# Raw float32 weight tiles as the stationary operand in the projections of this core's tokens

### Which function is being tuned?

```python
a = rmsnorm(h, norm_mix[i])
hq, hf, hi, hg, aq, ak, av = jnp.split(a @ w_in[i], split_idx, axis=-1)
y_hg = hgrn2_mixer(hq, hf, hi, hg, lb_all[i], hg_norm[i])   # gated linear recurrence, 8 heads of 128
y_att = chunk_attention(aq, ak, av, rel_bias[i])            # 8 heads of 128, chunks of 64 tokens
h = h + jnp.concatenate([y_hg, y_att], axis=-1) @ w_out[i]
h = h + conv_ffn(rmsnorm(h, norm_ffn[i]), w_up[i], conv_w[i], conv_b[i], w_down[i])  # 2048 -> 2 x 5632 -> 2048
gate = jax.nn.sigmoid(rmsnorm(h, norm_ple[i]) @ w_ple_gate[i])
h = h + gate * (p[i] @ w_ple_proj[i])                       # 256 -> 2048
return rmsnorm(h, final_norm)
```

### What was edited?

All projections but keys and forget leave the high and low parts. The raw float32 weight tile of 128 x 128 is stationary and 66 or 64 token columns move in float32, four matmuls for each 128 x 512 of weights, so results lie channels by tokens. The transpositions go. RMS factors are applied across the free axis, and sums of squares are taken by matmuls with a matrix of ones. The out projection is done in two row halves, attention ("OA") and recurrence ("OB"); two column chunks of "OA" come between value steps. The convolution's additions move from GpSimd to VectorE, and the result is stored channels by tokens.

```diff
...
-for _kind, _count, _halves in [
-        ("O", DC, KT // 2),
-        ("U", 2 * UC, KT // 2),
-        ("D", DC, FFT // 2),
-        ("G", DC, KT // 2)]:
-    for _c in range(_count):
+    if _step in (5, 6):
+        OF += [("OA", _step - 5, _k) for _k in range(4)]
+for _kind, _first, _count, _halves in [
+        ("OA", 2, DC, KT // 4),
+        ("OB", 0, DC, KT // 4),
+        ("U", 0, 2 * UC, KT // 2),
+        ("D", 0, DC, FFT // 2),
+        ("G", 0, DC, KT // 2)]:
+    for _c in range(_first, _count):
         OF += [(_kind, _c, _k) for _k in range(_halves)]
...
-WHOLE = {_half for _half in OF if _half[0] in ("AV", "IV")}
-
-WHOLE |= {("G", 0, 5), ("G", 1, 5), ("G", 2, 3), ("G", 2, 6), ("G", 3, 0), ("G", 3, 2)}
-SPLIT_HALVES = [_n for _n in range(HALVES) if OF[_n] not in WHOLE]
+SPLIT_HALVES = [_n for _n in range(HALVES) if OF[_n][0] in ("K", "F", "XA", "XR")]
...
+            pool.wait_ge(gain_in, 16)
+            for i in range(4):
+                for part in (2 * i, 2 * i + 1):
+                    pool.wait_ge(x_in[part], 16)
+                nc.gpsimd.tensor_tensor(own_x[:, 4 * i:4 * i + 4, :], xs[:, 4 * i:4 * i + 4, S - T:S],
+                                        over_tokens(gain[:, 0, 4 * i:4 * i + 4], T), ALU.mult).then_inc(own_x_ready, 1)
...
-            def copy_own(i, kind, c):
-
-                act.wait_ge(half_done, LAST[kind, c] + 1)
-                if i == 0:
-                    act.wait_ge(tok_ready, 1)
-                if i >= 2:
-                    act.wait_ge(own_turned, i - 1)
-                nc.scalar.activation(own_tok[i % 2][0:T, :], bank[2 + i % 2][0:T, :], ACT.Copy,
-                                     scale=tok_rstd[0:T, ST:ST + 1]).then_inc(own_copied, 1)
...
+            def square_h(r, c):
+
+                i = DC * r + c
+                first = HALO if r else 0
+                act.wait_ge(h_ready, DC + i + 1)
+                if i >= 2:
+                    act.wait_ge(h_summed, i - 1)
+                nc.scalar.activation(h_sq[i % 2][:, :, first:T], h[:, 4 * c:4 * c + 4, first:T],
+                                     ACT.Square).then_inc(h_squared, 1)
...
+            def scale_own(i, kind, c):
+
+                dve.wait_ge(half_done, LAST[kind, c] + 1)
+                if kind == "AQ":
+                    dst = aq[:, GH * c:GH * c + GH, :]
+                elif kind == "RQ":
+                    dve.wait_ge(q_zeroed, 1)
+                    dst = qg[c][:].rearrange("p (h t) -> p h t", t=P)[:, :, Q0:P]
+                else:
+                    dst = gate[:, GH * c:GH * c + GH, :]
+                nc.vector.tensor_tensor(dst, channel_tiles(bank[2 + i % 2], T), over_tiles(rstd[:, S - T:S], T),
+                                        ALU.mult).then_inc(own_scaled, 1)
...
+            def scale_u(j):
+
+                dve.wait_ge(half_done, LAST["U", j] + 1)
+                dve.wait_ge(h_factored, 1)
+                if j >= 2:
+                    dve.wait_ge(last_tap, j - 1)
+                nc.vector.tensor_tensor(u_sb[j % 2][:], channel_tiles(out_bank("U", j), T), over_tiles(h_rstd[:], T),
+                                        ALU.mult).then_inc(u_scaled, 1)
...
-            def own_columns(n, k, out, x_hi, x_lo, t0, t1, tiles, ready=None):
+            def own_tokens(n, k, out, tokens, x, tiles, at=0, clear=True, close=True):
 
                 for kk in range(2):
                     kt = 2 * k + kk
-                    if ready is not None:
-                        pe.wait_ge(ready[0], ready[1] + kt // 4 + 1)
-                    hi, lo = parts(n, kk, S)
-                    nc.tensor.matmul(out, x_hi[:, kt, t0:t1], hi, start=kt == 0, stop=False)
-                    nc.tensor.matmul(out, x_lo[:, kt, t0:t1], hi, start=False, stop=False)
-                    mm = nc.tensor.matmul(out, x_hi[:, kt, t0:t1], lo, start=False, stop=kt == tiles - 1)
-                return mm
-
-            def paired_columns(n, k, out, both, tiles, ready):
-
-
-                for kk in range(2):
-                    kt = 2 * k + kk
-                    if ready is not None:
-                        pe.wait_ge(ready[0], ready[1] + kt // 4 + 1)
-                    hi, lo = parts(n, kk, S)
-
-                    if kt < tiles - 1:
-                        nc.tensor.matmul(out[:], both[:, kt, :], hi, start=kt == 0, stop=False)
-                    mm = nc.tensor.matmul(out[0:OWN, :], both[:, kt, 0:OWN], lo, start=False, stop=False)
-                    if kt == tiles - 1:
-                        mm = nc.tensor.matmul(out[:], both[:, kt, :], hi, start=False, stop=True)
-                return mm
-
-            def whole_columns(n, k, out, both, ready):
-
-                for kk in range(2):
-                    kt = 2 * k + kk
-                    if ready is not None:
-                        pe.wait_ge(ready[0], ready[1] + kt // 4 + 1)
-                    mm = nc.tensor.matmul(out[:], both[:, kt, :].bitcast(F32), raw(n)[:, kk * S:(kk + 1) * S],
-                                          start=kt == 0, stop=False)
+                    for m in range(4):
+                        mm = nc.tensor.matmul(out[:, at + m * tokens:at + (m + 1) * tokens],
+                                              raw(n)[:, kk * S + m * P:kk * S + (m + 1) * P], x(kt),
+                                              start=clear and kt == 0 and m == 0, stop=close and kt == tiles - 1 and m == 3)
...
+                    mm = own_tokens(n, k, bank[2 + s % 2], T, lambda kt: own_x[:, kt, :], KT)
...
+                elif kind == "OA":
+                    if k % 2 == 0:
+                        pe.wait_ge(y_att, k // 2 + 1)
+                    if i >= 2 and k == 0:
+                        pe.wait_ge(h_ready, i - 1)
+                    mm = own_tokens(n, k, out_bank(kind, i), T, lambda kt: y[:, kt, :], HEADS)
...
+                    mm = own_tokens(n, k, out_bank(kind, i), T, lambda kt: n_f[:, kt, :], KT)
                 elif kind == "D":
-                    mm = paired_columns(n, k, bank[4 + i], f_both, FFT, (fl_ready, 0) if i == 0 else None)
+                    if i == 0 and k % 2 == 0:
+                        pe.wait_ge(f_ready, k // 2 + 1)
+                    if i >= 2 and k == 0:
+                        pe.wait_ge(h_ready, 2 * DC + i - 1)
+                    mm = own_tokens(n, k, out_bank(kind, i), OWN,
+                                    lambda kt: f_own[:, 4 * (UC - 1 - kt // 4) + kt % 4, :], FFT)
...
+            def sum_h(r, c):
+
+                i = DC * r + c
+                first = HALO if r else 0
+                pe.wait_ge(h_squared, i + 1)
                 for k in range(4):
-                    kt = 4 * c + k
-                    mm = nc.tensor.transpose(bank[4 + c][:, k * tokens:(k + 1) * tokens],
-                                             h[0:tokens, kt * P:(kt + 1) * P], ident[0:tokens, 0:tokens])
-                mm.then_inc(h_turned, 1)
-
-            def sort_tokens():
-
-                pe.wait_ge(h_squared, DC)
-                pe.wait_ge(order_ready, 1)
-                nc.tensor.matmul(bank[4][0:T, S - DC:S], halo_first[0:T, :], ssq[0:T, 0, :], start=True,
-                                 stop=True).then_inc(h_sorted, 1)
-
-            def turn_u(j):
-
-                pe.wait_ge(u_copied, j + 1)
-
-                pe.wait_ge(*((last_tap, j - 1) if j >= 2 else (h_ready, 2 + j + 1)))
-                for k in range(4):
-                    mm = nc.tensor.transpose(bank[2 + j % 2][:, k * T:(k + 1) * T], u_tok[j % 2][0:T, k * P:(k + 1) * P],
-                                             ident[0:T, 0:T])
-                mm.then_inc(u_turned, 1)
+                    mm = nc.tensor.matmul(bank[(6, 2, 3)[r]][:, first:T], ones[:], h_sq[i % 2][:, k, first:T],
+                                          start=c == 0 and k == 0, stop=c == DC - 1 and k == 3)
+                mm.then_inc(h_summed, 1)
...
```

More of the change, by code:

```diff
@@ L53 @@
 GH = 4
-SQUARES = 6
+UW = 2048
+HW = UW // 2
+SQUARES = 4
 WARM = 13
@@ L132 @@
 for _h in range(HEADS):
[L133 removed]
+    SC_AT.append(max([LAST["K", _h] + 2, LAST["AQ", _h // GH] + 2] + [x + 2 for x in SC_AT[-1:]]))
     KEYS_AT.append(max([LAST["K", _h] + 1, NORM_AT + 4] + [x + 1 for x in SC_AT[_h - 2:_h - 1] if _h >= 2]))
@@ L138 @@
 HIST_AT = [LEVEL_AT[1][-1] + 1, LEVEL_AT[1][-1] + 3]
+OWN_AT = [max(LAST[_part] + 1, SC_AT[-1] + 2 if _part[0] == "RQ" else 0) for _part in OWN_PARTS]
 LB_AT = LAST["K", 0] + 10
@@ L154, with split_at @@
 FIRST_FREE = [0] * RING + [LAST["IV", 3] + 1] * 2 + [LAST["XR", 0] + 1] * 2 + [LAST["F", HEADS - 1] + 1] * 4
-FIRST_FREE += [HIST_AT[1] + 3] * 2 + [HIST_AT[1] + 1] * 2 + [LAST["IV", 2] + 1, LAST["XA", 0] + 1, HIST_AT[1] + 1]
-LAST_HELD = [HALVES] * (RING + PAIRS) + [LAST["U", 0]] * 2 + [HALVES] * 2 + [LAST["U", 14], LAST["U", 6], FIRST["O", 0]]
+FIRST_FREE += [LAST["XR", 0] + 1] * 2 + [HIST_AT[1] + 1] * 4 + [LAST["XA", 0] + 1] * 2 + [LAST["IV", 3] + 1]
+LAST_HELD = [HALVES] * 23 + [LAST["U", 17], LAST["U", 1]]
```

(166 more changed lines are left out.)

513 lines of the change are left out of this document (143 added, 370 removed).

### Where does the old version spend its time?

One profiled execution on the slowest core, in us unless ns is written; L12 is line 12 of the kernel. 1 busy time (PEld: TensorE's weight loads), 2 busy tenths in 40 slices (PEclk: granted clock), 3 DMA queues, 4 the chain that ended last, 5 costly groups with the idle time before them and its releaser, 6 DMA issues.

```text
span 931.1 us, 11775 instructions; the slowest of 8 cores (927.0 to 931.1 us)
## 1 busy us (share of the span) xinstructions
PE 883.2 (95%) x4514; PEld 622.7 (67%) x4514; DVE 677.1 (73%) x796; ACT 576.1 (62%) x758; POOL 97.5 (10%) x76
## 2 busy tenths in 40 slices
PE   7999999999999999999899999999999989998784
PEld 6765677777889999999565555565656644454342
DVE  4776666676664432221799899999999999998885
ACT  5764446555322122321687888888888887886765
POOL 0000000000000000000000133332333340000011
PEclk9999999999999999999999999999999999999998
DMA  8995545465228338755999999999999999999993
GB/s 262 319 298 189 180 181 183 179 225 190 86 88 271 137 136 260 284 184 180 323 342 344 343 337 339 342 339 334 342 347 334 336 340 347 333 339 345 345 329 104
DMA packets 36818, 249.46 MB, mean 268 GB/s; under 512 B 4630, under 2 KB 5014, under 8 KB 7574
## 3 DMA queue, kind: packets, MB, share of 16 engines
q1 hardware_dynamic: 36237, 247.34, 77.9%
q10 hardware_dynamic: 525, 1.36, 0.5%
HBM read 248.16 MB, written 0.52 MB: 267 GB/s over the span
## 4 chain that ended last, share of the span: by engine, by line
PE 68%; DVE 15%; DMA 9%; ACT 4%; issue 2%; SPq 1%; ACTq 0%; DVEq 0%
PE bank L1421 11%; PE bank L1422 11%; PE bank L1423 11%; DVE ring_lo L944 10%; DMA ring<-in_weights 6%; PE bank L1410 6%; PE bank L1343 5%; PE bank L1345 5%; PE bank L1344 5%; DMA spare<-in_weights 4%; PE bank L1385 3%; PE bank L1386 3%; PE bank L1388 3%; ACT w_hi L644 2%; DVE spare_lo L944 1%
## 5 line engine op out<-in xcount | busy, mean ns | idle before, releaser
L944 DVE TENSOR_TENSOR ring_lo<-ring,w_hi 128x1024 fp32r<-128x1024 f32 x368 | 451.6, 1270 | 72.6 <-ACT w_hi L644 71.1
L644 ACT ACTIVATE w_hi<-ring 128x1024 fp32r<-128x1024 f32 x368 | 377.6, 1056 | 150.7 <-PE bank L1345 91.0
L1421 PE MATMUL bank<-w_hi,n_hi 128*66 128x512 f32 x352 | 139.5, 396 | 2.4 <-DVE n_lo L1178 2.1
L1422 PE MATMUL bank<-w_hi,n_lo 128*66 128x512 f32 x352 | 138.4, 393 | 0.0
L1423 PE MATMUL bank<-ring_lo,n_hi 128*66 128x512 f32 x296 | 116.4, 393 | 0.0
L611 POOL TENSOR_TENSOR tap<-tap,tap 128x256 f32<-128x256 f32 x22 | 36.4, 1653 | 600.0 <-DVE tap L1188 598.8
L1343 PE MATMUL bank<-a_hi,w_hi 128*128 128x512 f32 x224 | 89.7, 401 | 1.3 <-DVE ring_lo L944 1.3
L1436 PE MATMUL bank<-w_hi,f_both 128*128 128x512 f32 x172 | 77.7, 452 | 12.7 <-DVE ring_lo L944 9.3
L1345 PE MATMUL bank<-a_hi,ring_lo 128*128 128x512 f32 x224 | 87.4, 390 | 0.0
L1344 PE MATMUL bank<-a_lo,w_hi 128*128 128x512 f32 x224 | 87.3, 390 | 0.0
L701 ACT ACTIVATE mixed<-bank,gain 128x264 f32<-128x264 f32 x32 | 15.4, 482 | 111.8 <-PE bank L1388 111.8
(11 more groups left out here) (223 smaller groups left out, 1404.8 us busy)
## 6 DMA issues: line engine op xcount, KB each, us to landing
ring<-in_weights SPq DMA_DIRECT2D x192, 1024.0 KB, 17.9
spare<-in_weights SPq DMA_DIRECT2D x27, 1024.0 KB, 17.4
ring<-in_x_rows SPq DMA_DIRECT2D x7, 1024.0 KB, 5.7
xs<-in_x SPq DMA_DIRECT2D x8, 512.0 KB, 13.0
bias<-in_bias SPq DMA_DIRECT2D x1, 1056.0 KB
ring<-in_weights SPq DMA_DIRECT2D x4, 256.0 KB, 7.6
ring<-in_weights SPq DMA_DIRECT2D x2, 512.0 KB, 13.5
spare<-in_x_rows SPq DMA_DIRECT2D x1, 1024.0 KB, 6.6
```

The source lines that it names most:

```text
L644: nc.scalar.activation(high_part(n), raw(n), ACT.Copy).then_inc(hi_ready, 1)
L944: nc.vector.tensor_tensor(low_part(n), raw(n), high_part(n).bitcast(F32), ALU.subtract).then_inc(lo_ready, 1)
L1421: nc.tensor.matmul(out, x_hi[:, kt, t0:t1], hi, start=kt == 0, stop=False)
L1422: nc.tensor.matmul(out, x_lo[:, kt, t0:t1], hi, start=False, stop=False)
```

### How fast was the old version?

| | |
|---|---|
| median of 3 runs | 933.5 us (933.45 to 933.62) |
| the profiled execution | 932.93 us, its span 931.1 us |
| PE busy | 883.2 us, 95% |
| VectorE (DVE) busy | 677.1 us, 73% |
| ScalarE (ACT) busy | 576.1 us, 62% |
| low parts, line 944 (DVE) | x368 into the ring, 451.6 us, 1270 ns each; x52 into spare places, 63.8 us |
| value projections, line 1410 (PE) | records x416 on the ring, x96 on spare places |
| up projection, lines 1421 to 1423 on n_hi, n_lo (PE) | x352 each of high x high and high x low |
| DMA | 249.46 MB, mean 268 GB/s |

### What was predicted before the run?

TensorE was taken to become the bound everywhere, at 0.89 us a row tile against 0.77 for its bytes. The out projection begins near 464 us; 464 + 592 + 11 + 3 + 14 = 1084; predicted 1082 us, range 1055 to 1105.

### Did it help?

Run time went up by 15.6%.

The changed kernel takes 1078.95 us, the kernel before 934.13 us (medians of 10 runs each); the ratio of the undisturbed runs is 1.156, interval 1.154 to 1.158. The profiled execution spans 1077.5 us against 931.1, so 146.4 us have to be found. The time lies 3 us from the predicted 1082.

The account below looks back on a forecast made before the run.

Parts of the forecast that it names:

- Taking the price from the values: Value projections before the change: 32 records in 3.57 us, two per matmul, so 0.223 us each and 0.89 us a row tile.
- The sum: Whole kernel, by row tiles: out projection begins near 464 us, then 592, 11, 3 and 14 us, giving 1084 us.
- 22 us, less 5 for the transpositions and early splits: Own projections among keys and forget: 96 x (0.89 - 0.66) = 22 us more, less some 5 us.
- 592 us for 664 row tiles: From the out projection on: 64 + 352 + 176 + 8 + 64 = 664 row tiles at 0.89 us each.
- The term of 3 us for waits between stages: From the out projection on: waits between stages add about 3 us.
- the tail: At the end of the kernel: taken as 14 us.
- Less split work buys nothing once the DMA is no longer late.: Whole kernel: bytes stay the same, so relieving split work on VectorE and ScalarE brings no gain; no size given.
- The way to the other side: Raw-tile matmul costs 0.11 us; DMA bounds second half, 511 less about 50 us, ending near 925; faster by over 0.2%: 0.04.

### Why was the prediction right?

It forecast 1082 us, slower, and 1078.95 was measured.

**The main cause.** TensorE's time for a row tile of 128 x 512 weights rose from 0.70 us (three fp32r matmuls 0.23 us apart) to 0.89 us (four float32 matmuls of two records, 0.111 us each: 450 records in 50 us), above the 0.77 us in which the DMA brings its bytes at 340 GB/s. There are 760 such tiles. That the whole time now hangs on these matmuls was shown by leaving out 712 of them: on the four cores that kept their clock the span fell by 158 to 161 us, and 712 x 0.222 is 158.

**Taking the price from the values.** The prediction took 0.223 us a matmul from the value projections of the kernel before, the one place that already held a raw float32 weight tile with 66 columns moving. It held: 0.222 us.

**What the price consists of.** The prediction did not say, and this is where runs were needed. It is the load of the float32 tile, twice for each matmul. With 33 columns moving instead of 66 a record took as long at either clock (20 records touch 2 us at 1.00; 471 in 100 us at 0.50). With 128 moving it took 0.111 us still (898 records in 100 us), and 1075 us in all on the cores with full clock. With 64 of the 128 weight columns loaded it fell to 0.060 us and the kernel to 917.8 us. With the upper 16 bits alone, one pass in bfloat16, a matmul took 0.033 us and the kernel 872.1 us. The Trainium skill, "TensorE: Matmul & The Clock Gate", section "LDWEIGHTS (loading the stationary operand)", gives the load as the number of columns over 1.2, an estimated 107 ns for 128 and 53 ns for 64. At clock 1.00 and in float32 the trace agrees, with 111 and 60 ns; at 0.50 a record took 212 ns, and there the measurement decides. Its section "Weight-path perf modes — Fast Weight Load (FWL) and DoubleRow" says that a fast load applies to 128 weight columns unless the type is FP32; the 0.033 us in bfloat16 against 0.111 us fits it. The Trainium skill, "FP8 and Floating Point Precision", section "TensorE Precision Notes", counts four passes for true FP32. Here a float32 matmul has two records, and one of 512 columns takes 0.43 us, nearly twice the 0.23 us between fp32r matmuls of 512 columns, which fits four.

**The sum.** For the projections of the own tokens among keys and forget (96 row tiles) the prediction put 22 us, less 5 for the transpositions and early splits, and the first mixing of the values began 17.0 us later, as the two together say. That is partly luck. The 22 rest on 0.66 us a row tile before, from 228 records in 50 us of which 16 are transpositions; with 0.70 the term is 18, and what came off beside it was about 1 in all, not 5. The out projection was to begin at 464 us: the values ended at 478 us with two column chunks of it, 14.3 us, already done between them. From there the prediction put 592 us for 664 row tiles: 5312 records at 0.1114 us (898 in 100 us) are 592. The term of 3 us for waits between stages was over-sized: from 478 to 1067 us PE was idle 0.4 us. So was the tail: 10.3 us from the last gate matmuls at 1067.2 to the end, against 14. The terms came to 1084, and less these 6.3 us to 1077.7, against a span of 1077.5. The forecast of 1082 is 2 us below its own sum, without a reason given, and the median has about 1.5 us outside the span.

**"Less split work buys nothing once the DMA is no longer late."** It held: VectorE and ScalarE lost 423 and 403 us of work, and the kernel grew slower. In the down and gate stages of the kernel before, VectorE had released TensorE last (19.7 us of waits for low parts at the fp32r matmuls there), but beside a DMA that was full at 340 GB/s. With TensorE nearly emptied by the one-pass matmuls and the split work gone too, the part from the up projection to the end took 446.8 us, no less than the 432.5 of the kernel before: the stream of the weights bounds it.

**The way to the other side.** The prediction's strongest rival took one record's time, 0.11 us, for a matmul and named 925 us. The matmul has two records at full price, as the values showed. With the operands swapped back and everything still raw float32 the kernel took 1058.9 us, a row tile 0.86 us: the price comes with true float32 and not with the orientation.

**What it did not consider.** The clock. It stayed near 1.00 in the changed kernel (means of 0.988 to 0.997 over its runs), so the sum held. The runs around it show that this was not a given.

### What carries over to other kernels?

A raw float32 matmul that saves splitting work on other engines is paid on TensorE: cost it in records and loads, not in columns. With 64 moving columns against a 128 x 128 float32 tile the array is load-bound (0.111 us a record), and 128 columns cost the same; three fp32r matmuls over 512 columns, 0.70 us, were cheaper for the same weights than 0.89. Look first for the same operand form elsewhere in the kernel and take its distance between records as the price, without records of another kind in the count, then set it against the bytes' time of the stage. Relief of engines that are not the bound is worth nothing until that comparison is won.

### What did the runs show that was not expected?

The granted clock fell to 0.50 for long stretches in three of the kernels. When only 33 columns moved for each load, it fell and came back several times and then, between 521 and 533 us, fell for good on all eight cores; that kernel took 1658.7 us. PE was busy without a gap before some of these falls: from 492 to 494 us it stood at 1.00 and from 496 to 498 us at 0.50, with 33 columns moving and PE busy in all of both stretches. With 66 columns but three of four matmuls cores 2, 3 and 6 had a mean of 0.671: it fell between 457 and 460 us, within about 2 us after a wait of 1.05 us for ScalarE, and stood at 0.50 from there to the end (471 records in 100 us). The other five cores had the same wait and passed it at 1.00 (898 records), though one of them fell at 884 us. In the one-pass kernel in bfloat16 the clock fell at about 435 us, as PE began to wait for weights, and stayed at 0.50 on all cores; there it cost nothing that shows, as PE was busy only a third of the time.

With 128 columns moving, the granted clock stood at 0.81 for stretches of about 159 us on pairs of cores (six cores had means of 0.917 to 0.968), and at 0.50 only at the start and the end. With 512 columns moving no core had a mean below 0.995.

A stream of short float32 matmuls behind 128-column loads thus risks the clock. The slices of busy time do not warn of it, only the granted clock does. The Trainium skill, "TensorE: Matmul & The Clock Gate", section "What's actually happening", lets the gate follow how busy the array has been, with 1.2 and 2.4 GHz as its levels. The rows show both, as 0.50 and 1.00, and 0.81 beside them; and the profile's busy share was full when the clock fell at 33 columns. Why some cores keep it and others don't was not settled.
